# Expert stage: GpSimd waits for a shared block's adding store one block later

## What was changed

Before, each step of GpSimd ended with a wait for its own store to land, and then freed one buffer. Now the steps of the shared blocks end otherwise: step 0 waits for nothing and frees nothing, steps 1 to 15 wait for the store of the block before and free its buffer, and step 15 also waits for its own store and frees that buffer too. The count before the first routed block is the same as it was. The steps of the routed blocks are unchanged.

```diff
@@ -2002,6 +2002,16 @@
                 elif not late:
                     gather(xq)
 
+
+
+                if isinstance(b, int):
+                    if b:
+                        pool.wait_ge(y_added[1 - q], ((b - 1) // 2 + 1) * 16)
+                        pool.sem_inc(yo_free, 1)
+                    if b == NSH - 1:
+                        pool.wait_ge(y_added[q], added)
+                        pool.sem_inc(yo_free, 1)
+                    return
                 pool.wait_ge(y_added[q], added)
                 pool.sem_inc(yo_free, 1)
 
```

## What the kernel has to compute

```python
def _moe_ffn(u, w_router, e_bias, w13, w2, ws13, ws2):
    ...                       # scores, top 8 of 64 experts, tokens sorted into blocks of 128
    def body(acc, blk):       # one block of 128 tokens of one expert
        tok, wt, e = blk
        xb = jnp.take(h_pad, tok, axis=0)
        gate, up = jnp.split(xb @ w13[e], 2, axis=-1)
        y = (jax.nn.silu(gate) * up) @ w2[e]
        return acc.at[tok].add(y.astype(jnp.float32) * wt[:, None]), None
    ...
    sg, su = jnp.split(h @ ws13, 2, axis=-1)
    shared = (jax.nn.silu(sg) * su) @ ws2
    return (acc[:n].astype(u.dtype) + shared).reshape(bsz, s, d)
# around it: x = LayerNorm(ALPHA * x + (1 + g2) * ffn)
```

## Where the time went without the edit

| | |
|---|---|
| time, median of 3 | 3274.16 us |
| the profiled execution, its own time | 3276.66 us |
| its span | 3274.9 us |
| granted TensorE clock, mean | 0.964 |
| busy: TensorE | 2987.0 us (91%) |
| busy: VectorE | 2061.8 us (63%) |
| busy: GpSimd | 1054.3 us (32%) |
| busy: ScalarE | 1051.0 us (32%) |
| first adding store of the expert stage | 1449.9 us |
| last adding store | 3184.1 us |

### Its profile

How to read it: one execution, slowest core, us unless ns; L and a number is a source line. 1 busy time by engine, 2 the same in 40 slices (tenths; PEclk the granted TensorE clock), 3 DMA queues, 4 the chain that set the end, 5 groups by cost and what they waited for, 6 DMA issues and landing times. The chain is left out here.

```text
span 3274.9 us, 60231 instructions
## 1 busy us (share of the span) xinstructions
PE 2987.0 (91%) x17292; PEld 2145.6 (66%) x17293; DVE 2061.8 (63%) x3375; ACT 1051.0 (32%) x1718; POOL 1054.3 (32%) x1352
## 2 busy tenths in 40 slices
PE   7988999899989998968799999999999999999980
PEld 3436554655475447546688888888777888888770
DVE  1284778677867686655466675667666666565647
ACT  0122222222222223221244353445444444444421
POOL 2002031203020302015344444454455444444543
PEclk8989999999999999978899999999999999999995
DMA  8421221032103210143777788778888788788865
GB/s 303 178 80 46 110 97 58 2 116 91 58 2 116 106 42 2 62 151 67 212 226 230 218 267 233 230 225 279 253 255 245 234 238 247 204 248 226 258 139 218
DMA packets 113791, 537.92 MB, mean 164 GB/s; under 512 B 15572, under 2 KB 15700, under 8 KB 93066
## 3 DMA queue, kind: packets, MB, share of 16 engines
q1 hardware_dynamic: 55420, 342.92, 27.9%
q0 software_dynamic: 55888, 188.58, 24.9%
q10 hardware_dynamic: 2368, 4.81, 0.4%
HBM read 408.19 MB, written 128.07 MB: 164 GB/s over the span
## 5 line engine op out<-in xcount | busy, mean ns | idle before, releaser
L537 PE MATMUL bank<-arena 128*128 128x512 f32 x1344 | 592.5, 598 | 8.5 <-DVE arena L1015 8.5
L1561 PE MATMUL bank<-w_high,xt_high 128*128 (+1 forms) x1416 | 568.8, 402 | 32.1 <-DVE xt_low L1763 31.2
L1561 PE MATMUL bank<-w_high,xt_low 128*128 (+1 forms) x1416 | 556.7, 393 | 0.0
L1561 PE MATMUL bank<-w_low,xt_high 128*128 (+1 forms) x1416 | 554.9, 392 | 0.0
L537 PEld LDWEIGHTS bank<-arena 128*128 128x128 f32 x1344 | 254.1, 192 | 327.1 <-issue 314.6
L1801 DVE SCALAR_TENSOR_TENSOR yo<-bank,list_w,g2p 128x512 f32<-128x512 f32 x320 | 225.4, 746 | 262.6 <-PE bank L1579 134.3
L1744 DVE TENSOR_TENSOR w_low<-raw,w_high (+1 forms) x260 | 306.1, 1221 | 101.1 <-ACT w_high L1665 99.9
L1986 POOL DMA_INDIRECT y_acc<-yo,sidx x176 | 311.4, 1769 | 82.2 <-POOL sidx L1984 82.2
L1579 PE MATMUL bank<-w_high,ht_high 128*128 (+1 forms) x704 | 295.4, 420 | 42.9 <-issue 23.5
L1561 PEld LDWEIGHTS bank<-w_high,xt_high 128*128 128x128 f32 x1416 | 268.4, 190 | 88.7 <-issue 37.1
L1665 ACT ACTIVATE w_high<-raw (+1 forms) x260 | 260.2, 1052 | 151.0 <-issue 134.6
(11 more groups left out here) (454 smaller groups left out, 4568.6 us busy)
## 6 DMA issues: line engine op xcount, KB each, us to landing
raw<-in_w SPq DMA_DIRECT2D x65, 2048.0 KB, 10.7
raw<-in_w SPq DMA_DIRECT2D x65, 1024.0 KB, 6.7
arena<-in_w_in SPq DMA_DIRECT2D x28, 1536.0 KB, 7.7
wout<-in_w_mod SPq DMA_DIRECT2D x8, 2048.0 KB, 9.3
arena<-in_w_mod SPq DMA_DIRECT2D x4, 2048.0 KB, 11.0
arena<-in_xt SPq DMA_DIRECT2D x4, 2048.0 KB, 11.5
factors<-in_x SPq DMA_DIRECT2D x16, 512.0 KB, 12.1
u_rows<-tmp SPq DMA_DIRECT2D x16, 512.0 KB, 2.6
```

The lines of the kernel that those rows point to most:

```text
L537: mm = pe.matmul(bank[n % 4][:, :], wb[g % 2][:, c, (n % GRP) * P:(n % GRP + 1) * P], ut[:, c, :], start=(c == 0), stop=(c == DC - 1))
L1561: mm = pe.matmul(bank[2 + q][:, :], xt_p[q][xp][:, k, :], w13p[wp][:, bass.ds(par * DC + k, 1), :].rearrange("p a n -> p (a n)"), start=(k ...
```

## Expected

The expert stage was taken as TensorE-bound except its 16 shared blocks, where TensorE idled 25.3 us from 1520 to 1620 us. Savings of 7 + 7 + 4 + 3 = 21 us gave 3253 us, range 3241 to 3268.

## Measured

Change in run time: -0.61%.

| | before | after |
|---|---|---|
| time, median of 20 runs each | 3295.95 us (3267.76 to 3308.16) | 3276.71 us (3250.89 to 3283.95) |
| ratio, 95% interval | | 0.9939 (0.9919 to 0.9960) |
| the profiled execution, its own time | 3276.66 us | 3266.90 us |
| its span | 3274.9 us | 3265.1 us |
| first routed block's store starts | 1648.35 us | 1624.66 us |

The change saves 0.61% (0.40% to 0.81%), some 20 us. The time after is nevertheless 3276.71 us and not near 3253: the kernel before, whose three first runs had a median of 3274.16 us, has one of 3295.95 us in 20.

The account below looks back on a forecast made before the run.

Parts of the forecast that it names:

- the 21 us: Whole saving forecast: 7 us list writes, 7 reading of the lists, 4 first gathers, 3 clock.
- a stretch where TensorE is busy without a gap: Routed blocks, behind the 16 shared ones: TensorE is busy without a gap there, so they keep the 21 us.
- That the routed blocks keep the gain: Routed blocks behind the shared ones: the 21 us gained earlier stay, as TensorE is busy there.
- a wait of about 6 us each time: Shared blocks: GpSimd's landing wait between a block's store and its next issue, about 6 us, taken away by the change.
- List writes: Before blocks 5 and 6: without the waits at blocks 3 to 5 GpSimd catches up, 7 of 7.7 us.
- Reading of the lists: Block 10: stores of blocks 8 and 9 no longer hold back the reading; 7 of 9.3 us.
- First gathers: Block 12: gathers waited 11.90 us for a landing, will share DMA engines with weight loads; 4 of 8.3 us.
- the clock: Shared blocks: a steadier TensorE should bring some 3 us through a higher granted clock.
- The way to the other side: Buffer release behind list writes and store issue: VectorE waits 3 us more at four list writes, 12 us, giving 3286 us.

## Afterwards

### Why the saving came near the sum and the predicted time was too low

**The main cause of the measured outcome.** GpSimd no longer waits for the store that it has just issued before it goes on with the next work. The routing's DMAs behind that wait (list writes, reading of the lists, first gathers) start earlier, and VectorE and TensorE, which waited for them and for a `yo` buffer, do not stand still. In the profile VectorE waited 17.0 us for buffers and 10.4 us for the lists in the shared blocks, and afterwards 0 and 1.5 us; TensorE's idle time from 1520 to 1620 us fell from 25.3 to 5.9 us, and the first routed store started 23.7 us earlier. Timed, the ratio is 0.9939 (0.9919 to 0.9960). Between VectorE's writes for blocks 5 and 16 24.0 us were gained. With the later wait in steps 0 to 7 alone it was 16.8 us. With it in steps 8 to 15 alone it was 16.1 us, of which 4.3 us arose before the first changed step and so are not its effect. With only the wait ahead of the lists put back it was 18.0 us, so that wait cost 6 us. These are from one profile each; the timed ratios of the two halves (0.9978 and 0.9981, each give or take 0.4%) are too wide to confirm them.

**The step that failed: the level from which the 21 us were taken off.** The prediction took 3274.16 us, the median of three runs, as the kernel's time, and 3253 us with a range of 3241 to 3268 us followed. In 20 runs the same kernel has a median of 3295.95 us (3267.76 to 3308.16). The measured time, 3276.71 us, lies 8.7 us above the range. Of the 23.7 us by which it exceeds the forecast, 21.8 are the level and 1.9 a smaller saving of the medians (19.2 instead of 21 us). As a ratio the forecast was 3253 / 3274.16 = 0.9935, and the measured ratio is 0.9939. The three runs had a warning in them: they lay 26 us apart (3268.97 to 3295.19), almost as wide as the whole range that was given.

**What makes the level uncertain, and a second false step.** The prediction called the routed blocks a stretch where TensorE is busy without a gap, on the evidence of 30 us of it, 1620 to 1650 us. Over the whole stretch of 160 blocks this did not hold: from 1650 to 3100 us TensorE stood idle for 30.2 us before the change and for 37.0 and 51.1 us in two profiles after it. VectorE waited 128.3 us for GpSimd before the change, and this could be read off the page: of VectorE's 262.6 us of idle time ahead of line 1801, TensorE ended only 134.3 us, and GpSimd's idle time of 583.7 us ahead of line 1955 ended with the landing of the adding store for 580.4 us. Those blocks still wait for their own store, and the time they take varies from one execution to the next: 1549.2 and 1566.7 us in two profiles of the changed kernel, whose first routed stores started within 0.1 us of each other, and 1535.8 to 1571.9 us in six profiles of kernels with the same routed code, by and large rising with VectorE's waits for GpSimd from 128.3 to 259.2 us. When the routed blocks added to fixed rows, so that their wait could be moved one block later too, those waits fell from 200.9 to 2.5 us, TensorE's idle time from 41.0 to 2.8 us, the routed blocks took 1495.4 instead of 1556.0 us, and four runs lay within 8.8 us where ten of the kernel with the old wait lay within 32 us. So the wait for the own store costs time there and goes with the spread. What makes it dearer in one execution than in the next was not tried and stays open.

**That the routed blocks keep the gain** held in the timed runs: some 20 us by the ratio, with an interval of 13 to 27 us, against 23.7 us at the first routed store. The pair of profiles seemed to say otherwise, since 13.5 of the 23.7 us were gone at the last store; this is smaller than the 17.4 us by which the last store moved between two profiles of the same changed kernel, and the execution profiled before was a short one, 19.3 us under its kernel's median. An effect of a few microseconds on the routed blocks can't be ruled out by the intervals.

**The terms, place by place.** The prediction spoke of a wait of about 6 us each time; that is the time from issue to landing (median 6.2 us), while GpSimd itself stood idle for about 4 us of it (3.97 us ahead of the last list writes), as it issues other work first. List writes, up to block 9: 7 us forecast, 9.1 measured. Reading of the lists, from block 9 to block 12: 7 forecast, 11.7 measured (VectorE's writes were 9.1 us ahead at block 9 and 20.8 at block 12). First gathers, to block 16: 4 forecast, 2.9 measured. The forecast had 3 us apart for the clock; it is contained in the measured ones, as the granted clock rose from 0.91, 0.87 and 0.74 to 1.00, 0.91 and 1.00 in the stretches from 1520 to 1560, to 1600 and to 1620 us. The sum is 23.7 us for 21. That it came so close is in part luck: the reading of the lists was put 4.7 us too low, and the 3 us for the clock, which no run measures by itself and for which the prediction gave no row, made up for most of it. The prediction added the places as if they were independent, and one thing shows that they are not wholly so. A GpSimd that had caught up at block 8 issued that store 2.2 us ahead of the weight loads and had it landed in 6.0 and 6.1 us in two profiles, with the whole change and with steps 0 to 7 alone; a late one issued it 2.0 to 2.1 us behind them and had it landed in 11.6 and 11.7 us in two others. With steps 0 to 7 alone 5.8 us of the 16.8 were gained behind block 8, where the code is that of before; this size is from one profile, and two executions of the same code differed by 4.3 us.

**The way to the other side did not come.** The prediction named as its strongest danger that the release of a buffer now stands behind the next block's list writes, at 3 us each time. In the profile after VectorE waits for GpSimd at no shared block: GpSimd starts the four list writes at 1465.5, 1480.3, 1501.8 and 1517.5 us, right behind its step before, and has issued the block's store before the buffer is wanted.

**How long a landing takes.** In "DMA: Bandwidth & Descriptors", section "Anatomy of one DMA — SWDGE (gpsimd) path", the Trainium skill puts a fixed cost of about 2.0 us on such a DMA, most of it the receipt of the write, and adds the bytes at 436 GB/s; for the 512 KB of one block that gives an estimate of 3.2 us. The trace of before has 6.2 us as the median from issue to landing in the shared blocks and 7.3 us in the routed ones, for a store that adds; here the measurement decides. In its section "Rules for kernel authors" the same page of the Trainium skill says that an accumulating DMA beside another access of the same bytes can lose a write, so that the earlier one's semaphore has to be waited for. No run here shows such a loss; it is a reason why the routed blocks, which may share rows, kept their wait.

### What to carry to other kernels

A wait for an engine's own store at the end of its step also delays whatever that engine issues next; where it stands only to free a buffer, move it behind the next issue, and look above all at steps with much other work for that engine. Before a few microseconds are forecast as a time, look at how far the given runs lie apart: where they are apart by more than the gain, the ratio is what can be forecast, and the range of the time has to hold their spread. And ask the whole stretch behind the change what its engines wait for, not its first 30 us: there 60 us came free once fixed rows allowed the later wait.

### What the runs showed that was not expected

- The same adding store landed in 6.2 us when it was issued 2.2 us ahead of a 2 MB weight load, and was waited for 11.8 us when it was issued 2.1 us behind one. Two further profiles, one of either order, gave 6.0 and 11.6 us from issue to landing.
- With the wait for the landing one block later in the routed blocks, the stores took longer each (median 9.2 us instead of 7.8) and the blocks nevertheless went through at 9.40 us each.
- Two executions of one kernel that started their first routed store within 0.1 us of each other, near 1624.7 us, started the last one 17.4 us apart. VectorE waited 162.8 us for GpSimd in one and 239.3 us in the other, GpSimd 587.7 and 605.4 us for landings; what set them apart stays open.
